# The last token group of a fused decoder layer is summed in two parts, and the last updates of the first two groups move from VectorE to ScalarE and GpSimd

## The edit

The last product's summing goes over four groups of columns (`ENDS`: 384, 384, 128, 132) instead of three. For the first two, ScalarE multiplies `Y` by the weight per channel, in place, behind the square of the same four blocks, and GpSimd multiplies by the root and adds the residual, four blocks in one instruction each. VectorE updates the third group between the bank additions of the fourth, and the fourth at the end. SyncE loads and stores 16 pieces instead of 12, in the same order of waits.

```diff
@@ -33,6 +33,7 @@

 GP = [(0, 256), (256, 512), (512, 768), (768, 1028)]
 GAINS = ["g_mix_pre", "g_mem_pre", "g_ffn_pre", "g_mem_kv", "g_mix_post", "g_mem_post", "g_ffn_post"]
+ENDS = [(0, 384), (384, 768), (768, 896), (896, 1028)]
 NJ = 16
 TAIL = 3
 AHEAD = 3
...
@@ -1061,7 +1062,7 @@
         for j in last:
             pe.wait_ge(*self.d_wf[self.ff.index(("f2", j)) % 4]("f2", j))
             pe.wait_ge(*self.hdn(j, 2, 3))
-        for gi, (lo, hi) in enumerate(GROUPS):
+        for gi, (lo, hi) in enumerate(ENDS):
             for dc in range(16):
                 bk = self.pe_room(("FT", gi, dc))
                 for j in last:
@@ -1073,8 +1074,8 @@
                 if dc in (5, 9, 13):
                     self.pe_stat(("f", gi), dc // 4 - 1, self.sqf[(dc // 4 - 1) % 2], hi - lo)
                 if dc == 1 and gi:
-                    self.pe_stat(("f", gi - 1), 3, self.sqf[1], GROUPS[gi - 1][1] - GROUPS[gi - 1][0])
-        self.pe_stat(("f", 2), 3, self.sqf[1], 260)
+                    self.pe_stat(("f", gi - 1), 3, self.sqf[1], ENDS[gi - 1][1] - ENDS[gi - 1][0])
+        self.pe_stat(("f", 3), 3, self.sqf[1], 132)

@@ -1478,9 +1479,23 @@
                 elif gi:
                     act.wait_ge(*self.stq(("f", gi - 1), q + 2))
                 act.activation(out=self.sqf[q % 2][:, :, 0:hi - lo], in_=self.Y[q // 2][:, q % 2 * 4:q % 2 * 4 + 4, lo:hi], func=AF.Square).then_inc(self.sqd.up(("f", gi), q), 1)
+                if gi < 2 and q:
+                    self.act_gain(gi, q - 1)
             if gi >= 2:
-                act.wait_ge(*self.nrm("f", gi - 2, 3))
+                act.wait_ge(*self.last_nrm(gi - 2)("f", gi - 2, 3))
             self.act_root(("f", gi), hi - lo, self.rsf[gi % 2])
+            if gi < 2:
+                self.act_gain(gi, 3)
+
+    def act_gain(self, e, q):
+
+        act = self.nc.scalar
+        lo, hi = ENDS[e]
+        act.wait_ge(*self.sqd(("f", e), q))
+        for c in range(4 * q, 4 * q + 4):
+            y = self.y_of(c, lo, hi)
+            i = act.activation(out=y, in_=y, func=AF.Copy, scale=self.gain("g_ffn_post", c))
+        i.then_inc(self.gsc.up(e, q), 1)

@@ -1782,9 +1797,17 @@

+    def last_nrm(self, e):
+
+        return self.nrg if e < 2 else self.nrm
+
+    def last_nx(self, e):
+
+        return self.nxg if e < 2 else self.nx
+
     def dve_last(self, gi, q):
         dve = self.nc.vector
-        lo, hi = GROUPS[gi]
+        lo, hi = ENDS[gi]
         n = hi - lo
         k = 4 * gi + q
         if q == 0:
@@ -1814,16 +1837,16 @@
                         dve.wait_ge(*self.mm("F2", j, dc, gi))
                         dve.wait_ge(*(self.evA(u) if j == 1 else self.evD(u)))
                         dve.tensor_tensor(out=y, in0=y, in1=self.bk(("F2", j, dc, gi))[:, 0:hi - lo], op=ALU.add).then_inc(self.evD.up(self.unit["F2", j, dc, gi]), 1)
-        for gi, (lo, hi) in enumerate(GROUPS):
+        for gi, (lo, hi) in enumerate(ENDS):
             for dc in range(16):
                 y = self.y_of(dc, lo, hi)
                 dve.wait_ge(*self.mm("FT", gi, dc))
-                dve.wait_ge(*self.evD(self.unit["F2", NJ - TAIL - 1, dc, gi]))
+                dve.wait_ge(*self.evD(self.unit["F2", NJ - TAIL - 1, dc, min(gi, 2)]))
                 dve.tensor_tensor(out=y, in0=y, in1=self.bk(("FT", gi, dc))[:, 0:hi - lo], op=ALU.add).then_inc(self.evD.up(self.unit["FT", gi, dc]), 1)
-                if gi and dc in (4, 7, 10, 13):
-                    self.dve_last(gi - 1, (4, 7, 10, 13).index(dc))
+                if gi == 3 and dc in (4, 7, 10, 13):
+                    self.dve_last(2, (4, 7, 10, 13).index(dc))
         for q in range(4):
-            self.dve_last(2, q)
+            self.dve_last(3, q)

...
@@ -1959,6 +1983,19 @@

+    def pool_last(self):
+        g = self.nc.gpsimd
+        for e, (lo, hi) in enumerate(ENDS[:2]):
+            n = hi - lo
+            g.wait_ge(*self.rsd(("f", e)))
+            for q in range(4):
+                yq = self.Y[q // 2][:, q % 2 * 4:q % 2 * 4 + 4, lo:hi]
+                g.wait_ge(*self.gsc(e, q))
+                g.tensor_tensor(out=yq, in0=yq, in1=self.rsf[e % 2][:, 0:n].unsqueeze(1).to_broadcast([128, 4, n]), op=ALU.mult).then_inc(self.nrg.up("f", e, q), 1)
+                g.wait_ge(*self.nrg("f", e, q))
+                g.wait_ge(*self.d_xf[(4 * e + q) % 5](4 * e + q))
+                g.tensor_tensor(out=yq, in0=yq, in1=self.xf[(4 * e + q) % 5][:, :, 0:n], op=ALU.add).then_inc(self.nxg.up("f", e, q), 1)
+
     def program_sp(self):
         self.sp_proj()
         self.sp_queries()
@@ -2168,11 +2205,11 @@
         sp.wait_ge(*self.mm("F1", NJ - 1, 2, 3))
         for k in range(5):
             rows_in(k)
-        for k in range(12):
+        for k in range(16):
             gi, q = k // 4, k % 4
-            lo, hi = GROUPS[gi]
-            sp.wait_ge(*self.nx("f", gi, q))
-            if k + 5 < 12:
+            lo, hi = ENDS[gi]
+            sp.wait_ge(*self.last_nx(gi)("f", gi, q))
+            if k + 5 < 16:
                 rows_in(k + 5)
             sp.dma_start(out=_piece(self.o_y, lo, hi - lo, q), in_=self.Y[q // 2][:, q % 2 * 4:q % 2 * 4 + 4, lo:hi]).then_inc(self.d_y[k % 2].up(k), 16)
         for kk in range(46, 52):
...
```

More of the change, by code:

```diff
@@ L452, in plan @@
                         add(("F2", j, dc, gi), "A" if j == 0 else "D")
-        for gi in range(3):
+        for e in range(4):
             for dc in range(16):
-                add(("FT", gi, dc), "D")
+                add(("FT", e, dc), "D")
         self.hid_order = [(j, gi, ft) for gi in range(3) for j in range(AHEAD) for ft in range(4)]
@@ L462, in plan @@
                                                     ("s3", 1), ("s2", 3), ("s3", 2), ("s4", 1), ("s3", 3), ("s4", 2), ("s4", 3)]
-                    + [("f", gi) for gi in range(3)]):
+                    + [("f", e) for e in range(4)]):
             self.stats[key] = len(self.stats)
@@ L588, in flags @@
         self.hdn = mk("hidden")
-        self.nrm = mk("rows_divided"); self.nx = mk("rows_updated")
+        self.nrm = mk("rows_divided"); self.nx = mk("rows_updated"); self.gsc = mk("rows_times_gain"); self.nrg = mk("rows_divided_pool"); self.nxg = mk("rows_updated_pool")
         self.lnx = mk("mem_log_of_sum"); self.rcx = mk("mem_reciprocals")
@@ L1835, in program_pool @@
         self.pool_ffn()
+        self.pool_last()
     def load_chunk(self, slot, src, *key):
@@ L2185, in sp_final @@
         sp.wait_ge(*self.d_po(4))
-        sp.wait_ge(*self.d_y[0](10))
-        sp.wait_ge(*self.d_y[1](11))
+        sp.wait_ge(*self.d_y[0](14))
+        sp.wait_ge(*self.d_y[1](15))
 def _build():
@@ L2210, in _tokens_first @@
     out = []
-    for lo, hi in GROUPS:
+    for lo, hi in ENDS:
         out.append(a[:, 16 * lo:16 * hi].reshape(128, 16, hi - lo).transpose(2, 1, 0).reshape(-1, D))
```

## The computation

```python
D_MODEL = 2048
D_FF = 4 * D_MODEL
...
def rmsnorm(x, g):
    xf = x.astype(jnp.float32)
    y = xf * lax.rsqrt(jnp.mean(xf * xf, axis=-1, keepdims=True) + EPS) * g.astype(jnp.float32)
    return y.astype(x.dtype)
...
    hf = jnp.square(jax.nn.relu(jnp.einsum('ntd,df->ntf', rmsnorm(x, g_ffn_pre), w_ff1)))
    x = x + rmsnorm(jnp.einsum('ntf,fd->ntd', hf, w_ff2), g_ffn_post)
```

## Where the time went without the edit

| what | value |
|---|---|
| median of 3 runs | 1791.29 us (1789.62 to 1795.24) |
| the profiled execution's own time | 1789.34 us |
| its span in the trace, slowest core | 1788.3 us (cores 1766.3 to 1788.3) |
| TensorE matmuls busy (PE) | 1625.2 us, 91% |
| VectorE busy (DVE) | 672.9 us, 38% |
| ScalarE busy (ACT) | 532.7 us, 30% |
| GpSimd busy (POOL) | 71.2 us, 4% |

### One profiled run, no edit

One profiled execution on the slowest core, in us unless ns is written; L12 is line 12 of the kernel. 1 busy time (PEld: TensorE's weight loads), 2 busy tenths in 40 slices (PEclk: granted clock), 3 DMA queues, 4 the chain that ended last, 5 costly groups with the idle time before them and its releaser, 6 DMA issues.

```text
span 1788.3 us, 32130 instructions; the slowest of 8 cores (1766.3 to 1788.3 us)
## 1 busy us (share of the span) xinstructions
PE 1625.2 (91%) x11936; PEld 1114.1 (62%) x11952; DVE 672.9 (38%) x1372; ACT 532.7 (30%) x1016; POOL 71.2 (4%) x141
## 2 busy tenths in 40 slices
PE   4499999994799999866999999999999999999994
PEld 1256564563588887745566666666666666666654
DVE  2103331214634054545510433455334553345157
ACT  2123321110156346555646122111221112211221
POOL 1000000200101000000000000000000000000000
PEclk9799999997999999988999999999999999999997
DMA  9935576996998643489638243342433424334245
GB/s 209 171 91 185 157 140 174 177 180 112 186 191 169 122 127 118 134 190 177 178 71 160 54 95 65 78 92 51 95 66 77 95 49 95 67 76 95 89 128 163
DMA packets 102103, 221.26 MB, mean 124 GB/s; under 512 B 10432, under 2 KB 72384, under 8 KB 97472
## 3 DMA queue, kind: packets, MB, share of 16 engines
q0 software_dynamic: 17920, 111.87, 35.0%
q1 hardware_dynamic: 84032, 107.33, 21.2%
HBM read 287.60 MB, written 43.44 MB: 185 GB/s over the span
## 4 chain that ended last, share of the span: by engine, by line
PE 80%; DMA 10%; DVE 5%; ACT 2%; issue 2%; SPq 2%; POOL 0%; DVEq 0%; ACTq 0%; POOLq 0%
PE bank L1025 25%; PE bank L1056 20%; PE bank L663 7%; PE bank L855 6%; PE bank L650 5%; PE bank L1070 4%; PE bank L740 3%; PE bank L635 2%; DMA wall<-w_in_l 2%; PE bank L723 2%; DMA x_scr<-Y 2%; PE bank L810 2%; DMA q_scr<-qst 2%; DMA x<-xp 1%; DVE hT L1513 1%
## 5 line engine op out<-in xcount | busy, mean ns | idle before, releaser
L1025 PE MATMUL bank<-mixed,w 128*128 128x384 bf16 (+1 forms) x3072 | 450.0, 308 | 0.0
L1025 PEld LDWEIGHTS bank<-mixed,w 128*128 128x128 bf16 x3072 | 299.2, 97 | 146.2
L1056 PE MATMUL bank<-hid,w 128*128 128x384 bf16 (+1 forms) x2496 | 364.7, 308 | 0.0
L1056 PEld LDWEIGHTS bank<-hid,w 128*128 128x128 bf16 x2496 | 243.1, 97 | 119.5
L1816 DVE TENSOR_TENSOR YA<-YA,bank 128x384 f32<-128x384 f32 (+1 forms) x288 | 138.6, 509 | 436.8 <-PE bank L1056 427.4
L1450 ACT ACTIVATE rl<-bank 128x384 f32<-128x384 f32 (+1 forms) x192 | 87.5, 456 | 574.0 <-PE bank L1025 574.0
L650 PE MATMUL bank<-hT,wall 128*128 128x384 bf16 (+2 forms) x832 | 134.5, 321 | 33.1 <-DMA wall<-w_in_l 17.6
L1816 DVE TENSOR_TENSOR YB<-YB,bank 128x384 f32<-128x384 f32 (+1 forms) x288 | 138.3, 509 | 28.5 <-PE bank L1056 19.5
L650 PEld LDWEIGHTS bank<-hT,wall 128*128 128x128 bf16 x832 | 82.8, 101 | 82.9 <-issue 50.1
L855 PE MATMUL bank<-mixed,wo 128*128 128x256 bf16 (+1 forms) x1024 | 118.6, 275 | 3.2 <-DVE mixed L1682 3.2
L663 PE MATMUL bank<-wall,hT 128*128 128x512 bf16 x544 | 118.7, 379 | 0.0
(11 more groups left out here) (153 smaller groups left out, 1242.3 us busy)
## 6 DMA issues: line engine op xcount, KB each, us to landing
w<-w_ff_l POOLq DMA_DIRECT2D x29, 2048.0 KB, 13.0
wall<-w_in_l POOLq DMA_DIRECT2D x32, 512.0 KB, 21.6
x_scr<-Y SPq DMA_DIRECT2D x24, 512.0 KB, 7.4
wo<-w_out_l POOLq DMA_DIRECT2D x16, 512.0 KB, 16.0
x<-xp SPq DMA_DIRECT2D x8, 768.0 KB, 11.9
x<-xm SPq DMA_DIRECT2D x8, 768.0 KB, 9.4
xr<-xm_r SPq DMA_DIRECT2D x12, 512.0 KB, 5.8
xr<-x_scr SPq DMA_DIRECT2D x12, 512.0 KB, 8.2
```

Source lines behind the costliest of these rows:

```text
L1025: m = pe.matmul(out=bk[:, 0:hi - lo], lhsT=w[:, ft, c, :], rhs=self.mixed[:, c, lo:hi], start=(c == 0), stop=(c == 15))
L1056: m = pe.matmul(out=bk[:, 0:hi - lo], lhsT=self.w2[k % 4][:, cc, dc * 128:(dc + 1) * 128], rhs=self.hid[j % 3][:, cc, lo:hi], start=(cc == ...
```

## Timing with the edit

The kernel needs nearly the same time, 0.49% more.

The changed kernel took 1800.01 us (median of 6 runs, 1797.14 to 1802.73), the kernel before 1793.26 us in the same runs; the ratio is 1.0049 with a 95% interval of 1.0027 to 1.0071, that is about 9 us slower.

The account below looks back on a forecast made before the run. TensorE was nearly bound by its matmuls; its savings alone gave -8 us. But GpSimd's chain, 1744+8*3.6 = 1773, plus 2 for turns and about 14 of transfers, ends near 1789; median 2 above: 1792 us, range 1783 to 1805.

Parts of the forecast that it names:

- the likeliest case: Whole kernel: span ends near 1789 us, where it was; measured median about 2 us above, 1792 us; within 0.3% had chance 0.41.
- the slower side: Whole kernel: slower by over 0.3%, chance 0.34, as every 0.5 us more per GpSimd operation adds 4 us.
- if GpSimd and VectorE took turns, VectorE's third-group updates would add up to 7 us, put at 2: GpSimd's second-group work: taking turns with VectorE's four third-group updates of 1.7 us adds up to 7 us; 2 was booked.
- GpSimd needs 3.5 us for each operation and 0.1 between: After the second root, about 1744: eight whole GpSimd operations, each guessed at twice VectorE's 1.75 us, 0.1 between, ending at 1773.
- Short matmuls at 61 ns: TensorE, split last group: 384 matmuls of about 130 columns at 61 ns instead of 192 at 114, adding 1.6 us.
- The tail of the last group gets 5 us shorter in its updates: After the last matmul: VectorE's four last updates have 132 columns instead of 260, each losing about 1.7 of 3.0 us.
- The fourth group's residuals and 3.9 MB of transfers set the end: Behind GpSimd's last add: SyncE's fourth-group residual loads, and 3.9 MB of loads and stores, about 14 us with shorter rows.
- TensorE's idle time of 3.51 us before a sum of squares goes: TensorE, last product: VectorE's final updates delay the squares it sums; the change removes that 3.51 us stall.

## Afterwards

### Why the prediction was right or wrong

The measured 1800.01 us lies inside the range of 1783 to 1805, but the likeliest case was 1792 and no change, and the kernel became 0.49% slower (0.27 to 0.71%). The main cause is that a VectorE instruction with two operands in SBUF is held until the GpSimd instruction that runs has ended: the third group's first update took 14.0 us (1761.64 to 1775.61) instead of 2.0, and TensorE idled 12.04 us behind it. With the second operand of those updates read from PSUM and the other instructions kept, the update ran at its own speed beside GpSimd, and the idle time was 0.39 us. The ratio to the kernel before was 1.0004 (0.9971 to 1.0036) where the change has 1.0049 (1.0027 to 1.0071); these come from two series and their intervals overlap a little (1.0027 to 1.0036), so it is the traces that show the cause, and the ratios agree with it. That the time lies in the range was in part luck: the slower side was priced by slower GpSimd operations, 4 us for each 0.5 us, and GpSimd was as fast as forecast.

- *The step that failed: if GpSimd and VectorE took turns, VectorE's third-group updates would add up to 7 us, put at 2.* This was booked as a delay of GpSimd by VectorE, as long as VectorE's own work. GpSimd lost next to nothing: its last addition ended when it was forecast to without those 2 us. It is VectorE that was held, by about 12 us, as long as GpSimd's instructions (3.45 us each) and one at a time: in 14 us VectorE got five instructions through. And it was booked on GpSimd's path to the residuals, while it lay on a nearer one: VectorE runs in order, and behind the held update stand the last bank additions, which TensorE's sums and the last root wait for. The last root came 41.2 us after the second instead of 27.7 before. The Trainium skill, "SBUF — State Buffer", section "SBUF: two separate sides", calls the port pair that the two engines share an exclusive lock that is held for the whole instruction, for a VectorE operation "with two SBUF inputs" beside a GpSimd operation that reads SBUF; the traces agree: 3.44 us against 0.68 with one operand in PSUM.
- *GpSimd needs 3.5 us for each operation and 0.1 between: right.* It was 3.45 us, and its last addition ended 28.7 us after the second root, 28.8 forecast.
- *Short matmuls at 61 ns: right.* 48 of 128 columns took 2.84 us, 59 ns each. Not foreseen was the lower clock behind TensorE's pause: 48 of 132 columns took 5.46 us instead of 2.92, with a granted clock of 0.53 in that stretch (1.2 GHz most of the time).
- *The tail of the last group gets 5 us shorter in its updates: nearly.* From the last root to the last update it was 8.0 us instead of 12.2, and the whole tail with the store 11.1 instead of 16.0.
- *The fourth group's residuals and 3.9 MB of transfers set the end: not in the changed kernel.* When its root came, at 1788.0, the residuals were there (0.17 us of idle time, and that for VectorE's own multiply), and the store ended 3.1 us behind the last update. The chain was real but hidden: with the operand in PSUM, and so without the hold, a residual was 3.00 us late, and the end of the span came 45.6 us after the second root, 43.7 before. Its size was put too low, though: from GpSimd's last addition to the end it took 17.2 us there and 22.3 with GpSimd's instructions cut in four, where 14 was forecast, a little longer for rows half as long. How much of that comes from the short rows no run tried apart.
- *TensorE's idle time of 3.51 us before a sum of squares goes: it did, and others came.* Besides the 12.04 us, ScalarE, with four weight multiplications (2.12 us together) before its next square, made TensorE wait 2.16 us once.

Neither half of the change costs this alone. With only the move to GpSimd the ratio was 0.9991 (0.9972 to 1.0010): VectorE is held behind the last matmul, 8.9 us for an update instead of 3.1, which takes back what TensorE saved (the last root came 21.6 us after the second instead of 27.7). With only the split it was 1.0013 (0.9994 to 1.0032), with VectorE's updates of the second group in TensorE's way (4.19 us idle at one place). Together they put VectorE's two-operand updates in front of the additions that TensorE waits for, in the very stretch in which GpSimd runs. How much of the 2.5 us from the lower clock would come in without the pause wasn't tried apart; it went together with the pause: with the operand in PSUM and the idle 12 us gone, the same 48 matmuls took 2.92 us.

### What to carry to other kernels

Work given to GpSimd isn't free for VectorE: before moving an elementwise update there, list VectorE's instructions with two SBUF operands in the same stretch, count each as held until the running GpSimd instruction ends, and look at what stands behind them in VectorE's order. Keep such instructions out of that stretch, or take one operand from PSUM: an addition from a bank (0.29 us for 128 columns) and the update with its operand in PSUM were not held. Cutting GpSimd's instructions in four shortened TensorE's idle time (9.0 us instead of 14.2) but made GpSimd end 5.5 us later, and the time stayed 0.48% above before: look at what is issued behind GpSimd as well as at what it holds.

### What the runs showed of the hardware

- The hold has no mark in the profile: no idle time and no releaser, only VectorE instructions that last 2.90 to 3.50 us instead of 0.35, or 3.44 instead of 0.68. Comparing one shape's lengths within a kernel shows it.
- It is mutual. GpSimd's addition of 1536 columns took 4.17 us instead of 3.45 where a VectorE multiply of 1.2 us had got its turn first.
- GpSimd's cost per instruction is small: four of 384 columns took 3.87 us together, one of 1536 columns 3.45, so 0.14 us for each more.
